# Softmax denominators of a dilated-attention layer: bf16 weight sums kept per head, one sum over keys at the end

**Profile.** The page is one execution under the profiler, slowest core; times in us unless marked ns, Lnnn a source line. Parts: engine busy times, 40 slices in busy tenths (PEclk is TensorE's granted clock), DMA queues, the critical chain, the costliest instruction groups (busy, mean ns, idle before and its releaser), DMA issues.

```text
span 2340.0 us, 32158 instructions; the slowest of 8 cores (2325.1 to 2340.0 us)
## 1 busy us (share of the span) xinstructions
PE 2249.8 (96%) x11524; PEld 1044.9 (45%) x11524; DVE 1086.1 (46%) x1846; ACT 609.3 (26%) x1045; POOL 503.6 (22%) x610
## 2 busy tenths in 40 slices
PE   2899999998999999999999999999999999999999
PEld 1444444443444444444544544444444444434444
DVE  1254543446534454464545444766433444454444
ACT  2501011133111111245676675211122111111110
POOL 2120211034211120133544545310011221010100
PEclk8999999999999999999999999999999999999999
DMA  9654644048465473468244426841111543141302
GB/s 178 133 68 50 80 65 54 1 112 212 64 81 64 52 104 80 86 154 73 33 48 47 56 33 85 110 48 25 48 48 52 101 78 39 14 70 26 55 37 108
DMA packets 255114, 168.20 MB, mean 72 GB/s; under 512 B 171760, under 2 KB 235376, under 8 KB 253040
## 3 DMA queue, kind: packets, MB, share of 16 engines
q0 software_dynamic: 146832, 129.52, 36.3%
q1 hardware_dynamic: 108128, 36.62, 8.3%
HBM read 208.98 MB, written 20.97 MB: 98 GB/s over the span
## 4 chain that ended last, share of the span: by engine, by line
PE 87%; DMA 4%; DVE 2%; ACT 2%; issue 2%; SPq 1%; POOL 1%; another core or an unknown queue 0%; DVEq 0%; ACTq 0%; POOLq 0%
PE ps L215 87%; DMA Dw<-ffn_w_gate 2%; DMA C<-C 1%; SPq L215 1%; DVE A L215 1%; ACT Dw L215 1%; ACT C L215 1%; DVE B L215 1%; POOL C L215 0%; ACT A L215 0%; DMA A<-Dw 0%; DVE E L215 0%; POOL rstd L215 0%; DMA B<-Dw 0%; DVE C L215 0%
## 5 line engine op out<-in xcount | busy, mean ns | idle before, releaser
L215 PE MATMUL ps<-B,Dw 128*128 128x512 bf16 x6144 | 1380.4, 381 | 33.1 <-DVE E L215 9.1
L215 PEld LDWEIGHTS ps<-B,Dw 128*128 128x128 bf16 x6144 | 595.6, 98 | 741.7 <-issue 61.4
L215 DVE TENSOR_TENSOR A<-ps,A 128x512 f32<-128x512 f32 (+2 forms) x764 | 478.7, 644 | 180.4 <-PE ps L215 174.0
L215 ACT ACTIVATE E<-ps 128x512 f32<-128x512 f32 x296 | 176.5, 596 | 1315.0 <-PE ps L215 1287.6
L215 DVE TENSOR_TENSOR E<-ps,E 128x512 bf16<-128x512 f32 (+1 forms) x288 | 198.8, 690 | 645.3 <-PE ps L215 627.2
L215 PE MATMUL ps<-Dw,E 128*128 128x512 bf16 x2048 | 463.6, 379 | 7.0 <-DVE A L215 5.9
L215 PEld LDWEIGHTS ps<-Dw,E 128*128 128x128 bf16 x2048 | 195.4, 98 | 258.9 <-issue 32.8
L215 ACT ACTIVATE Dw<-ps 128x512 bf16<-128x512 f32 (+2 forms) x280 | 163.3, 588 | 260.7 <-PE ps L215 252.9
L215 POOL DMA_DIRECT2D Dw<-ffn_w_gate x62 | 44.4, 717 | 492.1 <-PE ps L215 492.1
L215 PE MATMUL ps<-B,C 128*128 128x512 bf16 x512 | 121.0, 379 | 0.0
L215 POOL TENSOR_TENSOR Dw<-Dw 128x256 bf16<-128x256 bf16 (+1 forms) x128 | 101.2, 795 | 58.8 <-ACT Dw L215 44.7
(11 more groups left out here) (94 smaller groups left out, 1098.9 us busy)
## 6 DMA issues: line engine op xcount, KB each, us to landing
Dw<-w_in POOLq DMA_DIRECT2D x60, 256.0 KB, 6.7
Dw<-ffn_w_down POOLq DMA_DIRECT2D x58, 256.0 KB, 6.6
Dw<-ffn_w_gate POOLq DMA_DIRECT2D x48, 256.0 KB, 5.2
Dw<-ffn_w_up POOLq DMA_DIRECT2D x48, 256.0 KB, 5.4
C<-w_ada POOLq DMA_DIRECT2D x24, 512.0 KB, 9.4
A<-xo POOLq DMA_DIRECT2D x4, 2048.0 KB, 11.9
x1s<-A POOLq DMA_DIRECT2D x4, 2048.0 KB, 7.3
A<-x1s POOLq DMA_DIRECT2D x4, 2048.0 KB, 9.1
```

What stands on the lines that cost most here:

```text
L215: ins = getattr(engine, name)(*a, **kw)
```

**Starting point.**

| | before |
|---|---|
| time, median of 3 runs | 2338.02 us (2337.32 to 2342.23) |
| time of the profiled execution | 2341.5 us |
| its span, slowest core (all cores) | 2340.0 us (2325.1 to 2340.0) |
| TensorE matmul busy | 2249.8 us, 96% |
| VectorE busy | 1086.1 us, 46% |
| ScalarE busy | 609.3 us, 26% |
| GpSimd busy | 503.6 us, 22% |
| chain that ended last: TensorE | 87% |
| granted TensorE clock of the cores, of full speed | 0.990 to 0.998 |
| busy from 1240 to 1260 us (attention stage), of 20 us | TensorE 20.00, VectorE 9.40, ScalarE 14.44, GpSimd 11.45 |

**Computes.**

```python
DILATED_CONFIGS = ((128, 1), (512, 4), (2048, 16))   # (window, dilation) of a group; 4 heads in each
# per group g: stride-gathered blocks of 128 queries against 256 keys (previous and own block)
    p = jnp.exp(s - m)
    denom = jnp.sum(p, axis=-1, keepdims=True)
    o = jnp.einsum('brhnqk,brhnke->brhnqe', p, vc) / denom
    lse = (m + jnp.log(denom))[..., 0]
# over the groups, per head
weights = jax.nn.softmax(jnp.stack(lses, axis=0), axis=0)         # (G, B, S, H) ~ denominators
o = jnp.einsum('gbsh,gbshe->bshe', weights, jnp.stack(outs, axis=0))
```

**Modification.** The softmax weights, summed over the two key blocks, are no longer multiplied by ones in each step. For the first group of a head GpSimd writes its pair sum straight into a bf16 tile `psum_all` of 2048 queries; for the other two groups VectorE adds the pair sum to it, in the order of the queries. In the normalization each of the four blocks of 512 queries gets one matmul with ones, from `psum_all`, and ScalarE's Ln reads its result from PSUM.

```diff
-    den = A[:, 4096:8192].bitcast(F32)
+    psum_all = A[:, 4096:6144]
+    dtmp = [A[:, 6144 + i * 1024:7168 + i * 1024].bitcast(F32) for i in range(2)]
...
-            tt("pool", out=PSs[s % 4], in0=pt[:, 0:256], in1=pt[:, 256:512], op=ALU.add)
+            tt("pool", out=psum_all[:, s * 256:(s + 1) * 256] if first else PSs[s % 4], in0=pt[:, 0:256], in1=pt[:, 256:512], op=ALU.add)
...
-            mm(p7[:, 256:512], ones_bf[:], PSs[s % 4], True, True)
-            for buf, o in ((num, 0), (den, 256)):
-                d, sh = canon(buf, g, s)
-                if first:
-                    cp(out=d, in_=sh(p7[:, o:o + 256]))
-                else:
-                    tt(out=d, in0=sh(p7[:, o:o + 256]), in1=d, op=ALU.add)
+            d, sh = canon(num, g, s)
+            if first:
+                cp(out=d, in_=sh(p7[:, 0:256]))
+            else:
+                tt(out=d, in0=sh(p7[:, 0:256]), in1=d, op=ALU.add)
+                d, sh = canon(psum_all, g, s)
+                tt(out=d, in0=sh(PSs[s % 4]), in1=d, op=ALU.add)
...
-                act(out=den[:, c], in_=den[:, c], func=AF.Ln)
-                act(out=den[:, c], in_=den[:, c], func=AF.Exp, scale=-1.0)
-                tt(out=oT[tb][:, h, :], in0=num[:, c], in1=den[:, c], op=ALU.mult)
+                p7, den = banks[tb % len(banks)], dtmp[tb % 2]
+                mm(p7[:], ones_bf[:], psum_all[:, c], True, True)
+                act(out=den, in_=p7[:], func=AF.Ln)
+                act(out=den, in_=den, func=AF.Exp, scale=-1.0)
+                tt(out=oT[tb][:, h, :], in0=num[:, c], in1=den, op=ALU.mult)
```

**Outcome.** Run time stayed within half a per cent, down by 0.24%.

| | before | after |
|---|---|---|
| time, median of 19 runs of each | 2342.47 us | 2336.63 us |
| ratio to before, 95% interval | | 0.9976 (0.9969 to 0.9983) |
| time of the profiled execution | 2341.5 us | 2335.14 us |
| its span, slowest core (all cores) | 2340.0 us | 2333.4 us (2318.9 to 2333.4) |
| TensorE busy | 2249.8 us | 2245.2 us |

The kernel became faster by 0.24%, 5.6 us by the ratio.

What follows compares the result with a forecast made beforehand. TensorE's matmul slots were taken as the bound: 10.6 us removed less 3.5 added, with 1 us regained and about 1 us of new wait, gave 2338.0 - 7.1 = 2330.9 us; predicted 2331.0 us, range 2326.0 to 2336.5 us.

Steps and rivals of the forecast that it cites:

- What bounds the stage: Attention stage: TensorE busy all 20.00 us of a stretch, VectorE 9.40; matmul slots count, VectorE's work almost nothing by itself.
- The 8.1 us of waits for VectorE: TensorE's largest wait for another engine in 400 us of the stage, read as 8.1 us in total.
- The removed matmuls: 96 matmuls with ones of 256 columns go, at a pitch of 0.11 us each: 10.6 us saved.
- The added matmuls: 16 matmuls with ones of 512 columns come, at a pitch of 0.22 us each: 3.5 us added.
- The new wait: Each head's first normalization matmul waits for VectorE's last bf16 addition: up to 0.5 us in four heads, about 1 us.
- The strongest way to the other side: bf16 additions slow VectorE and GpSimd, masked weights come late: TensorE waits 0.15 us in 96 steps, 14.4 us, about 2345 us.
- VectorE's relief: VectorE loses 40 us of PSUM reads, gains at most 27 us of additions; TensorE gets back an estimated 1 us.
- the start of the sum: The time of the kernel before, 2338.0 us, from which the forecast net of 7.1 us was subtracted.

**Why the prediction was nearly right in the change and missed its range.**

The main cause of the gain is the removal of 96 matmuls with ones of 256 columns from an engine that is busy nearly all the time. Put back alone into the changed kernel, unread, they cost 11.75 us in the attention stretch (from the first attention matmul to the first matmul of the last mixer stage, median of the eight cores), and 9.9 us on the core whose granted clock fell at the same place in both. The main reason that only 5.8 us (542.85 to 537.05) remain is the end of the last head, where the new matmuls wait in TensorE's queue for other engines: with a PSUM bank for each of the last head's four sums, and nothing else changed, the stretch fell from 537.05 to 531.25 us.

**What bounds the stage.** The prediction said that TensorE's slots count and VectorE's work by itself almost nothing. This held in the main. Without the 64 bf16 additions, 26.6 us of VectorE's time, the period of a head (from the normalization of one head to that of the next) stayed at 99.8 and 99.5 us against 99.85 and 99.7. But the 40 us of reads from PSUM that VectorE lost were worth more than the 1 us that the prediction gave them. With the 96 matmuls put back, so that VectorE's lighter work and the new sums alone were left of the change, the part from the first attention matmul to the last took 393.7 us (core 0) against 395.8 before (core 6), each without a fall of the clock in it: 2.1 us less. One reading behind this step was wrong too. The 8.1 us of waits for VectorE were not the attention's: 4.8 us of them are one wait before it, for a DMA behind VectorE, that the change does not act on.

**The removed matmuls.** The prediction had 96 times 0.11 us, 10.6 us, from the pitch of their starts and not from the 273 ns that the trace gives as the duration of one. This term was right: the 9.9 us at equal clock are 0.10 us for each. By the durations it would have been 26 us. The median of 11.75 us is larger because with the matmuls put back the granted clock fell at three places on seven of eight cores, and without them at one place on six and at two on two.

**The added matmuls.** This term was mis-sized: 16 times 0.22 us, 3.5 us, as if they took slots of a full engine. Added alone to the kernel before, they cost 0.5 us in the stretch, and the period of a head stayed at 103.0 us (within 0.05). In the normalization steps of the kernel before, TensorE had to wait. Its timeline (core 0) shows how:

```profile
1368.60 1.89 PE L215 MATMUL ps<-C,Dw 128*128 128x512 bf16 x8
...
1369.58 0.69 DVE L215 TENSOR_TENSOR A<-A 128x512 bf16<-128x512 f32 x1 [0.44 <-ACT A L215]
1370.19 0.68 DVE L215 CAST Dw<-ps 128x512 bf16<-128x512 f32 x1
...
1371.02 1.89 PE L215 MATMUL ps<-C,Dw 128*128 128x512 bf16 x8 [0.54 <-DVE Dw L215]
```

The cast that empties the bank of a projection of v stands in VectorE's queue behind a normalization multiplication, and that one waits for ScalarE's Exp. Eight matmuls from 1368.60 at 0.215 us each end their slots at 1370.32, and the next starts at 1371.02: 0.70 us are lost, more than the 0.54 us that the wait shows. There are two such places per head in three heads. The twelve matmuls that were put there cost nothing that could be measured. The Trainium skill states in "PSUM — Partial Sum Buffer", section "Engine vs sequencer instructions", that VectorE's queue is strictly first in, first out; the trace agrees, since the cast starts at 1370.19, as the multiplication before it ends (1369.58 and 0.69 us), though the last matmul into its bank stands before the group at 1368.60.

**The new wait.** This step failed. The prediction put it at up to 0.5 us in each of four heads, about 1 us in all, for VectorE's last addition. In the first three heads the size was near that, 1.4 us in all, but the wait was for ScalarE's Ln to leave the bank of the sum before, and not for VectorE; there a projection of 1.7 us lies between two sums. The last head is different, and the prediction treated it as one of four: there the scheduler runs the lane to its end in one go before the convolution groups may use the banks, so almost nothing lies between the sums, and they took two banks in turn, one of which the convolution needs next. TensorE waited 1.09 us for VectorE, then 0.22, 0.89 and 2.15 us for ScalarE, and with the half clock below this place gave back 7.1 us on core 0, where the prediction had 0.5 us of wait and 0.9 us of slots. The kernel before had Ln, Exp and multiplication of this part on other engines with a wait of TensorE of only 0.76 us; the change put a TensorE instruction in the middle of the chain, and what stood behind it waited too: no matmul started between 1459.58 and 1462.11 us.

**The clock.** The prediction had no term for it. The granted clock fell to 0.50, the level of 1.2 GHz, at about 1459.9 us, when TensorE had been idle for 2.2 of the last 3.9 us. It stayed there through the last wait and for 4.70 us of work, in which 11 matmuls of 512 columns started 0.43 us apart and not 0.215: 2.4 us lost, as much as the largest wait. With a bank for each sum the clock stayed at 1.00 in the same place on all eight cores. The Trainium skill says in "TensorE: Matmul & The Clock Gate", section "Part 1: The HAM clock gate (the "warmup" mystery)", that an idle array is given half the clock and that activity releases it; the trace agrees, since the clock fell during the waits and was 1.00 again behind those eleven matmuls. At another place the clock fell or not behind the same waits. Behind the last projection TensorE waits 1.09 and then 1.41 us in both kernels, and on core 0 the eight matmuls that follow took 3.40 us before the change (first line) and 1.89 us after it (second line):

```profile
1436.97 3.40 PE L215 MATMUL ps<-B,Dw 128*128 128x512 bf16 x8 [1.41 <-DVE A L215]
```
```profile
1421.09 1.89 PE L215 MATMUL ps<-B,Dw 128*128 128x512 bf16 x8 [1.41 <-DVE A L215]
```

The fall cost about 1.5 us and happened there on seven of eight cores of the kernel before and on two of eight of the changed kernel, but again on four of eight with a bank for each sum and on five of eight without the additions. That the changed kernel was spared it on six cores is no sure gain; what decides it is not shown.

**The strongest way to the other side.** The prediction named the bf16 additions and GpSimd slowing each other, with 0.15 us of wait in each of 96 steps. Some additions were held up beside GpSimd's instructions (below), but no wait of TensorE followed: without the additions the first three heads were no faster, and the stretch only 2.35 us shorter, at the last head.

**The sum.** From the first attention matmul to the last, core 0 became 13.0 us shorter (397.2 to 384.2): 9.5 us for the 96 matmuls (393.7 with them put back, without a fall of the clock), 2.1 us for VectorE's lighter work less the twelve new sums, and 1.4 us for the clock, which fell there on core 0 of the kernel before and not on its core 6 (395.8). Behind it, 7.1 us came back (145.5 to 152.6). With a bank for each sum 6.0 of them went (146.6); by the rows they are 3.3 us of waits for ScalarE and 2.4 us of half clock. The other 1.1 us are the four sums' own slots and the longer wait for VectorE, 1.09 us against 0.76. The net of 5.9 us on this core, 5.8 by the median, lies close to the 7.1 us forecast by luck: the added matmuls were priced too high (3.5 us), VectorE's relief too low (1 us) and the clock's fall in the kernel before was not foreseen, and against these stood a last head priced far too low.

**The absolute time.** The kernel became faster by 0.24%, within the class to which the prediction gave 0.72. But 2336.6 us lies 0.1 us above the range of 2326.0 to 2336.5 us. The step that put it there is the start of the sum: 2338.0 us, the median of three runs, where the kernel before measured 2342.5 us in 19. That is 4.5 us, more than the 1.3 to 1.5 us by which the forecast difference was off. From 2342.5 us the forecast change leads to 2335.4 us, and from 2338.0 us the measured change of 5.6 us leads to 2332.4: either lies in the range. One of the three runs had already shown 2342.23 us, and a range of less than half a per cent left little room for it.

**What to carry to other kernels.**

When work moves to a busy engine, look at the place and not only at the slot: a matmul where the engine waits anyway can cost next to nothing, and a matmul in the middle of a chain between other engines makes all that stands behind it wait for that chain. Look for the one instance of a repeated step that runs without its usual filler, often the last; there, give each member of the chain its own bank, so that the matmuls can all be issued before the first result is read. Before a total of waits is taken for a stage, see where its longest one stands: here more than half of the total lay in front of the stage. Keep the estimate as a difference or a ratio, and widen the range by what the start value itself may be off.

**What the runs showed of the hardware beyond that.**

A VectorE addition of 256 bf16 elements with both inputs in SBUF took 0.28 us in the median (0.28 to 1.06 us), where one that reads f32 from PSUM took 0.42 us. The mean was still 415 ns, because some additions that begin while GpSimd works end only just behind GpSimd's instruction. Timeline after, core 0:

```profile
1443.50 1.16 POOL L215 TENSOR_TENSOR Dw<-Dw 128x512 bf16<-128x512 bf16 x1 [0.16 <-ACT Dw L215]
1443.74 1.06 DVE L215 TENSOR_TENSOR A<-Dw,A 128x256 bf16<-128x256 bf16 x1
...
1444.86 0.67 POOL L215 TENSOR_TENSOR Dw<-Dw 128x256 bf16<-128x256 bf16 x1 [0.20 <-DVE A L215]
```

The addition began at 1443.74, while GpSimd's multiplication ran until 1444.66, and ended at 1444.80, 0.14 us behind it; GpSimd's next instruction waited 0.20 us for it. The Trainium skill says in "SBUF — State Buffer", section "Who interferes with whom", that a VectorE instruction with two SBUF inputs contends with a GpSimd instruction that reads SBUF; the trace agrees, with 1.06 us here beside 0.28 us. In this kernel it cost TensorE nothing that could be measured in the first three heads.

A wait in front of a matmul understates what is lost, here 0.54 us shown beside 0.70 us by the pitch of the starts, since the end of a matmul in the trace lies behind the start of the next one where they follow without a gap.
